# A streaming encoder on eight cores: new order tables and PSUM banks for an unchanged program

## The chip, the cores and the metric

One Trainium2 chip, all 8 cores. Each core runs the same program on its own prompt (2048 frames) and four short samples (16 frames each). The metric is the device time in microseconds of the slowest core.

## What is computed

Two layers over a stream of width 1024. Cut to what matters:

```python
def ab_layer(h, ...):                     # layer 0
    z = rms_norm(h, norm_g) @ w_in        # q, k, v, gate a, conv inputs, gate b, beta, alpha
    o_a = swa(q, k, v, sinks) * silu(a_g)             # window: own chunk of 64 and the two before it
    c = silu(causal_conv(b_qkv, conv_hist, conv_w))   # four taps
    o_b, s_new = gated_delta_rule(bq, bk, bv, beta, g, s0, chunk)
    o_b = rms_norm(o_b, o_norm) * silu(b_g)
    y = h + concatenate([o_a, o_b]) @ w_out

def pool_layer(h, ...):                   # layer 1
    u, gate = split(rms_norm(h, norm_g) @ w_in)
    pooled = trailing_means(u, (2, 4, 8, 16)) - u
    mixed = einsum('btgc,gcd->btgd', pooled, w_grp) * scale
    y = h + (mixed * silu(gate)) @ w_out
```

The prompt starts from empty states. The samples start from a key and value cache, four delta-rule states and short histories, all of them loaded. Outputs are both `y`, the last keys and values, the delta-rule states and the last rows of the convolution and of the pooled stream.

## The kernel before

**Tiles and units.** Tile 0 is the core's sample rows (64), tiles 1 to 16 are 128 frames each of the prompt. The delta rule works on units: unit 0 is tile 0, unit u holds tiles 2u-1 and 2u. Layer 1 takes the tiles in the places q = 0 to 16, the prompt's first, the samples last.

**Weights.** Layer 0's input projection stands in `Wab` in seven groups (c0, c1, c2 for the convolution's inputs, q, kv, and the gates ag and bg). GpSimd's queue loads them from L1804 on, in this order, together with the samples' caches and the masks. Layer 1's weights go to the same place: `WL(0)` to `WL(3)` (L1772) bring the input projection's four parts, each once the last use of what stood there is over (`PC` of unit 8, and `PQ` of tile 16). `WL(4)` (L1775, L1777) brings the group map and the output projection after the last gate `G.16.1`, and `WL(6)` (L1780, L1781) the band matrices. `WO` loads layer 0's output projection.

**Steps.** Each engine's program is a list of steps, each a small function of the same name on every engine that takes part. Those that matter here:

- `NB.t` transposes the normed tile; `PC.u.c.j` projects 128 channels of a unit for the convolution (8 matmuls of 259 columns, L620; `chan` at L596 for unit 0); `CA.u.c.b` runs the taps (first on ScalarE, L1075, three more on VectorE, L1315, or L1313 for unit 0) and `CB.u.c.b` the SiLU, whose results SyncE's queue stores (L1871) and `RI` reads back for a later unit.
- `PQ.t`, `PK.t` project queries, keys and values (`toks`, L601), `PN` norms them; `AT`, `AS`, `AV`, `AC` are the attention of a tile; `G.t.a` is a gate (32 matmuls, L596); `AC` on SyncE's queue stores the gated result and gate b, `CI` and `GI` read them back.
- `MX`, `MY`, `MZ`, `MW` find a bound for the samples' scores: VectorE squares the key cache (L1605), TensorE transposes and spreads the maximum (L1027, L1034).
- `DT`, `DY1` to `DY3`, `DG`, `DK`, `L1`, `LR.u.m`, `LX.u.m`, `LC1`, `LC2`, `DW` prepare a unit of the delta rule (norms, decays, a triangular inverse by levels m = 2 to 32); `KD` is GpSimd's part. `SA` and `SB` carry the state over the tiles, `ON`, `OB`, `OC` norm and gate the result; `SW`, `SK`, `SO` do the same for the four samples.
- `O.t.n` is half n of layer 0's output projection (8 matmuls, L943). VectorE adds the residual in `hx[n]` (L1552). SyncE's queue then stores the sum to `hd` (L1932), waits until it has landed, and loads the residual of the next tile into the same `hx[n]` (L1906).
- `E1.q`, `EN`, `E2.q` norm and transpose a tile of layer 1, `EU`, `EG` project it, `EP` pools, `EM` maps, `EO` projects out. On SyncE's queue `E1.0` waits for all of layer 0's uses of the buffers that it writes and for tiles 1 to 3 in `hd` (both halves), and then loads these three (L1943).

**What sets the order.** `ORDER_PE`, `ORDER_ACT`, `ORDER_DVE`, `ORDER_POOL` and `ORDER_SP` (L49 to L223) are written out; each engine works through its table in order and stops at a step whose semaphores are not there yet. The numbers behind the colon in `ORDER_PE` are the PSUM banks of a step. The waits belong to the steps and hold for any order.

The waits at the handover to layer 1, on SyncE's queue:

```python
e.dma_start(out=h_rows(t)[:, n * 512:(n + 1) * 512], in_=hx[n][0:size(t), :]).then_inc(st_h[n], 16)
if t + 1 < NTL:
    e.wait_ge(st_h[n], 16 * (t + 1))
    res_in(t + 1, n)
```

Of the kernel before, what the change touches and what calls it, by code (L numbers as in the profile page):

```python
# [2098 lines left out]
```

## Time and profile before

| | us |
|---|---|
| median of 3 runs | 904.75 (904.24 to 905.07) |
| the profiled execution | 905.8 |
| its span, slowest core (of 896.6 to 904.3) | 904.3 |
| PE busy | 709.3 (78%) |
| DVE busy | 584.1 (65%) |
| ACT busy | 497.6 (55%) |
| POOL busy | 224.4 (25%) |

Core 0 is the slowest and the one that the rows are from. The profiled execution took 905.8 us, of which the span from the first to the last instruction is 904.3. PE is TensorE's matmuls, DVE VectorE, ACT ScalarE, POOL GpSimd, SP SyncE, which issues most of the transfers. Times in rows are microseconds from the span's start.

### The profile page before, as it was taken

The numbers are of one execution on the slowest core, as the hardware profiler recorded it, in microseconds if no ns is written. First come the engines' busy times: TensorE is split into PE (matmuls) and PEld (weight loads), VectorE is DVE, ScalarE is ACT, GpSimd is POOL, SyncE is SP. The second block draws the span as 40 slices with busy tenths as digits, with TensorE's granted clock in tenths as the row PEclk, the third lists the DMA queues.
The fourth block names the chain that finished last, engine by engine and source line by source line (L and its number), as shares of the span: only waits on it lengthen the run. The fifth ranks groups of instructions, "written<-read, shape, count | busy, mean of one in ns | idle before, by whom it ended". The sixth has DMA issues, their size and how long they took to land.

```text
span 904.3 us, 25697 instructions; the slowest of 8 cores (896.6 to 904.3 us)
## 1 busy us (share of the span) xinstructions
PE 709.3 (78%) x8531; PEld 502.3 (56%) x8611; DVE 584.1 (65%) x1336; ACT 497.6 (55%) x983; POOL 224.4 (25%) x287
## 2 busy tenths in 40 slices
...
GB/s 158 185 162 55 48 38 101 124 91 83 41 120 37 76 30 136 75 41 89 43 72 123 130 126 178 177 54 95 78 117 154 120 117 54 134 84 108 121 63 47
DMA packets 39829, 87.83 MB, mean 97 GB/s; under 512 B 7503, under 2 KB 12879, under 8 KB 37910
## 3 DMA queue, kind: packets, MB, share of 16 engines
q1 hardware_dynamic: 35222, 68.01, 23.8%
...
## 4 chain that ended last, share of the span: by engine, by line
PE 43%; DVE 16%; DMA 16%; issue 13%; ACT 7%; POOL 3%; SPq 1%; DVEq 1%; ACTq 0%; POOLq 0%
PE psb L601 13%; PE psb L596 9%; DVE t_EA L1315 7%; DMA hd<-t_hx 5%; PE psb L620 5%; PE psb L943 4%; DMA t_cf<-cf 3%; DMA t_EA<-hd 3%; DMA rd<-t_EA 2%; PE psb L751 1%; DMA yp<-t_EA 1%; PE psb L1008 1%; DVE t_EA L1323 1%; ACT t_EA L1123 1%; ACT t_EA L1075 1%
## 5 line engine op out<-in xcount | busy, mean ns | idle before, releaser
L601 PE MATMUL psb<-t_Wab,t_EA 128*128 128x512 bf16 (+3 forms) x778 | 174.0, 369 | 12.2 <-DVE t_EA L1315 3.1
L1315 DVE SCALAR_TENSOR_TENSOR t_EA<-psb,t_par,t_EA 128x256 f32<-128x256 f32 x288 | 136.4, 481 | 33.0 <-ACT t_EA L1075 11.1
L596 PE MATMUL psb<-t_EA,t_Wab 128*128 128x128 bf16 (+1 forms) x2272 | 138.0, 221 | 4.8 <-DVE t_EA L1315 3.0
L596 PEld LDWEIGHTS psb<-t_EA,t_Wab 128*128 128x128 bf16 x2272 | 129.6, 100 | 8.1 <-issue 6.1
L601 PEld LDWEIGHTS psb<-t_Wab,t_EA 128*128 128x128 bf16 (+1 forms) x816 | 77.3, 100 | 84.2 <-issue 18.9
L620 PE MATMUL psb<-t_EA,t_Wab 128*128 128x259 bf16 x768 | 110.4, 295 | 7.3 <-DVE t_EA L1315 2.2
L620 PEld LDWEIGHTS psb<-t_EA,t_Wab 128*128 128x128 bf16 x768 | 75.9, 104 | 31.8 <-issue 13.9
L1082 ACT ACTIVATE t_EA<-t_EA 128x256 f32<-128x256 f32 (+1 forms) x108 | 42.4, 396 | 48.9 <-DVE t_EA L1313 21.0
L1075 ACT ACTIVATE t_EA<-psb,t_par 128x256 f32<-128x256 f32 x96 | 44.3, 471 | 26.6 <-PE psb L620 25.7
L1585 DVE SCALAR_TENSOR_TENSOR t_EA<-psb,t_scale_h,t_EA 128x128 bf16<-128x128 f32 (+1 forms) x136 | 37.6, 339 | 25.7 <-PE psb L1008 25.5
L1123 ACT ACTIVATE t_EA<-psb,t_negM 128x512 bf16<-128x512 f32 (+2 forms) x72 | 45.4, 655 | 14.1 <-PE psb L678 13.7
L1552 DVE TENSOR_TENSOR t_hx<-psb,t_hx 128x512 f32<-128x512 f32 (+1 forms) x34 | 23.2, 687 | 42.1 <-DMA t_hx<-xp 26.3
L1656 POOL TENSOR_TENSOR t_r<-t_r,t_half 128x10 f32<-128x10 f32 (+1 forms) x17 | 33.6, 1979 | 61.8 <-DVE t_r L1330 61.8
L943 PE MATMUL psb<-t_Woab,t_catA 128*128 128x512 bf16 (+1 forms) x122 | 33.7, 394 | 10.9 <-DMA t_catA<-cd 7.8
L1574 DVE SCALAR_TENSOR_TENSOR t_EA<-t_tg,psb 128x512 bf16<-128x512 f32 (+1 forms) x34 | 22.7, 668 | 29.1 <-ACT t_tg L1274 29.1
L1323 DVE SCALAR_TENSOR_TENSOR t_EA<-t_EA 128x256 bf16<-128x256 f32 x84 | 35.5, 439 | 5.8 <-ACT t_EA L1082 5.5
L1590 DVE TENSOR_TENSOR t_EA<-psb,t_EA 128x512 f32<-128x512 f32 (+1 forms) x34 | 23.3, 689 | 24.4 <-PE psb L601 24.3
L1475 DVE TENSOR_TENSOR t_R<-psb,t_cb 128x512 bf16<-128x512 f32 (+1 forms) x43 | 28.6, 666 | 11.6 <-PE psb L792 11.4
L943 PE MATMUL psb<-t_Woab,t_catB 128*128 128x512 bf16 (+1 forms) x134 | 35.9, 390 | 0.1
L1258 ACT ACTIVATE t_EA<-psb 128x512 bf16<-128x512 f32 (+1 forms) x34 | 20.1, 592 | 27.9 <-PE psb L601 18.8
L1166 ACT ACTIVATE t_X<-psb 128x512 bf16<-128x512 f32 (+2 forms) x42 | 24.3, 579 | 19.9 <-PE psb L807 19.9
L1274 ACT ACTIVATE t_tg<-psb 128x512 f32<-128x512 f32 (+1 forms) x34 | 19.7, 581 | 28.1 <-PE psb L596 24.7
...
## 6 DMA issues: line engine op xcount, KB each, us to landing
t_hx<-xp SPq DMA_DIRECT2D x32, 256.0 KB, 2.9
hd<-t_hx SPq DMA_DIRECT2D x32, 256.0 KB, 3.0
...
rd<-t_EA SPq DMA_DIRECT2D x21, 256.0 KB, 2.1
cd<-t_EA SPq DMA_DIRECT2D x16, 256.0 KB, 2.3
```

Source lines behind the costliest of these rows:

```text
L596: i = e.matmul(bank[b][:, c * NT:(c + 1) * NT], lhsT=W[:, k, c * 128:(c + 1) * 128], rhs=xT[:, k, 0:NT], start=(k == 0), stop=(k == 7))
L601: i = e.matmul(bank[b][0:NT, 0:n], lhsT=xT[:, k, 0:NT], rhs=W[:, k, 0:n], start=(k == 0), stop=(k == 7))
L620: i = e.matmul(bank[b][:, 0:259], lhsT=W0("c%d" % c)[:, k, j * 128:(j + 1) * 128], rhs=XT[u % 2][:, k, :], start=(k == 0), stop=(k == 7))
L943: i = e.matmul(bank[b][0:size(t), :], lhsT=cat, rhs=WO0[n][:, k, :], start=(k == 0), stop=(k == 7))
L1075: e.activation(out=yv[k % 3], in_=bank[bk][:, 3:259], func=AF.Copy, scale=w).then_inc(act_tap)
L1082: e.activation(out=thv[k % 2][:, 0:W], in_=yv[k % 3][:, 0:W], func=AF.Tanh, scale=0.5).then_inc(act_th)
L1123: e.activation(out=Pt[(n - 1) % 5][0:nk, 0:4 * NT], in_=bank[b][0:nk, 0:4 * NT], func=AF.Exp, scale=0.125, bias=negM[0:nk, v:v + 1]).then_ ...
L1315: e.scalar_tensor_tensor(out=yv[k % 3], in0=bank[bk][:, j:j + 256], scalar=w, in1=yv[k % 3], op0=ALU.mult, op1=ALU.add).then_inc(dve_tap)
L1323: e.scalar_tensor_tensor(out=conv_out(u, c)[:, b, 0:W], in0=th, scalar=1.0, in1=y, op0=ALU.add, op1=ALU.mult).then_inc(dve_silu)
L1475: return e.tensor_tensor(out=out[0:n, 0:64 * th].rearrange("p (t c) -> p t c", t=th), in0=bank[b][0:n, 0:64 * th].rearrange("p (t c) -> p ...
L1585: e.scalar_tensor_tensor(out=mgT[:, ch, 0:NT], in0=bank[b][:, c * NT:(c + 1) * NT], scalar=scale_h[:, ch:ch + 1], in1=gT1[q % 2][:, ch, 0: ...
L1656: e.tensor_tensor(out=r, in0=r, in1=half[0:NT, 0:10], op=ALU.pow).then_inc(pool_r10)
```

## The change

Nothing but the five tables and the banks: the same steps, each with its instructions and waits, in another order on every engine. `ORDER_DVE` is one line longer, so that every line behind it has a number one higher than before. Nearly every line of the tables differs; the first line of `ORDER_PE` and the stretch of `ORDER_SP` about the handover show the kind:

```diff
-NB.0:0 PC.0.0.0:1 NB.1:2 NB.2:3 MX:4 MY:5 PC.1.0.0:6 PC.1.0.1:7 PC.1.0.2:0 PC.1.0.3:1 PC.0.1.0:2 PQ.0:4 PK.0:3 PQ.1:5 PK.1:6
+NB.0:0 PC.0.0.0:1 NB.1:2 NB.2:3 PQ.0:4 PC.1.0.0:5 PC.1.0.1:6 PC.1.0.2:7 PK.0:0 PQ.1:1 PK.1:2 PQ.2:3 PC.1.0.3:5 MX:6 AT.0:7
...
```

On SyncE the steps of unit 8 up to the handover read, before: `CB.8.0.3 PK.16 CI.6 AC.12 CB.8.1.3 O.4.1 AC.13 AC.14 UH.8 O.5.0 GI.8 CB.8.2.3 CI.7 O.5.1 AC.15 AC.16 O.6.0 E1.0`, and now: `CB.8.0.3 AC.12 O.1.0 O.1.1 PK.16 CB.8.1.3 CI.4 AC.13 O.2.0 O.2.1 CB.8.2.3 AC.14 GI.5 GI.6 UH.8 AC.15 CI.5 O.3.0 AC.16 O.3.1 E1.0`. On TensorE, layer 0's steps from `O.5.0` on and `LR.5.2` to `LC2.5` now stand behind `E2.0`; on VectorE and TensorE `MX` and `MY` stand behind the first queries and keys.

On VectorE, at the start of the program, before:

```order
L1299 TENSOR_TENSOR t_EA<-psb,t_par 128x8x64
L1299 TENSOR_TENSOR t_EA<-psb,t_par 128x8x128
L1605 TENSOR_TENSOR t_o<-t_Woab 128x512
L1607 TENSOR_REDUCE t_mtmp<-t_o 128x8
L1609 TENSOR_REDUCE t_mtmp<-t_mtmp 128x1
L1313 SCALAR_TENSOR_TENSOR t_EA<-t_EA,t_par 128x64 x3
L1614 TENSOR_REDUCE t_mtmp<-psb 1x1
L1299 TENSOR_TENSOR t_EA<-psb,t_par 128x8x128
```

and now (L1300 is `NB`, L1314 the taps of unit 0, L1316 those of unit 1, L1324 `CB`, L1331 `PK`, L1606 the first of `MX`):

```order
L1300 TENSOR_TENSOR t_EA<-psb,t_par 128x8x64
L1300 TENSOR_TENSOR t_EA<-psb,t_par 128x8x128
L1314 SCALAR_TENSOR_TENSOR t_EA<-t_EA,t_par 128x64 x9
L1324 SCALAR_TENSOR_TENSOR t_Woab<-t_EA 128x64 x2
L1314 SCALAR_TENSOR_TENSOR t_EA<-t_EA,t_par 128x64 x3
L1324 SCALAR_TENSOR_TENSOR t_Woab<-t_EA 128x64 x2
L1300 TENSOR_TENSOR t_EA<-psb,t_par 128x8x128
L1316 SCALAR_TENSOR_TENSOR t_EA<-psb,t_par,t_EA 128x256 x9
L1324 SCALAR_TENSOR_TENSOR t_qraw<-t_EA 128x256 x2
L1331 TENSOR_REDUCE t_r<-t_EA 64x10
L1324 SCALAR_TENSOR_TENSOR t_qraw<-t_EA 128x256
L1331 TENSOR_REDUCE t_r<-t_EA 128x10
L1606 TENSOR_TENSOR t_o<-t_Woab 128x512
```

The three instructions of `MX` stood ahead of all taps, and now stand behind those of c0, for unit 0 and three quarters of unit 1.

On SyncE's queue, the end of unit 8 and the handover (`hd<-t_hx` is a store of `O`, `t_hx<-xp` its next residual, `rd<-t_EA` a store of `CB`, `cd<-t_EA` one of `AC`, `t_EA<-hd x3` is `E1.0`), before:

```order
L1932 DMA hd<-t_hx1 128x512
L1906 DMA t_hx1<-xp 128x512
L1891 DMA cd<-t_EA 128x1024 x2
L1865 DMA pbc<-t_uhist 128x36
L1932 DMA hd<-t_hx0 128x512
L1906 DMA t_hx0<-xp 128x512
L1897 DMA t_gB0<-cd 128x512
L1871 DMA rd<-t_EA 128x1024
L1903 DMA t_catA1<-cd 128x512
L1932 DMA hd<-t_hx1 128x512
L1906 DMA t_hx1<-xp 128x512
L1891 DMA cd<-t_EA 128x1024 x2
```

and now:

```order
L1872 DMA rd<-t_EA 128x1024
L1892 DMA cd<-t_EA 128x1024
L1898 DMA t_gB1<-cd 128x512
L1898 DMA t_gB0<-cd 128x512
L1866 DMA pbc<-t_uhist 128x36
L1892 DMA cd<-t_EA 128x1024
L1904 DMA t_catA1<-cd 128x512
L1933 DMA hd<-t_hx0 128x512
L1907 DMA t_hx0<-xp 128x512
L1892 DMA cd<-t_EA 128x1024
L1933 DMA hd<-t_hx1 128x512
L1907 DMA t_hx1<-xp 128x512
```

The last store of convolution rows and the stores of gates 14 and 15 now stand ahead of the last two residual stores before `E1.0`, which are those of tile 3; before, they were those of tiles 5 and 6.

On GpSimd, about `WL(4)` and `WL(6)`, before:

```order
L1763 TENSOR_TENSOR t_fo<-t_fo,t_half 128x4
L1775 DMA t_Wab<-wgrp 128x2048
L1777 DMA t_Wab<-woc 128x4096 x2
L1780 DMA t_EA<-bnd 128x1024
L1781 DMA t_EA<-bnd 128x1024
L1742 TENSOR_TENSOR t_Sm<-t_Sm,t_EE 128x512
```

and now:

```order
L1700 TENSOR_TENSOR t_DT<-t_cf,t_tv 128x512 x2
L1708 TENSOR_TENSOR t_kdec1<-t_kG,t_EE 128x512
L1710 TENSOR_TENSOR t_kG<-t_kG,t_EE 128x512
L1689 TENSOR_TENSOR t_rg<-t_cf,t_gg 128x512
L1708 TENSOR_TENSOR t_kdec1<-t_kG,t_EE 128x512
L1710 TENSOR_TENSOR t_kG<-t_kG,t_EE 128x512
L1776 DMA t_Wab<-wgrp 128x2048
L1778 DMA t_Wab<-woc 128x4096 x2
L1719 AFFINE_SELECT t_Bf<-t_Bf 128x512
L1781 DMA t_EA<-bnd 128x1024
```

The loads of layer 1's last weights now stand behind GpSimd's part of unit 5 (`DY3`, `KD`, `DG`).

## Rows read from the trace of the kernel before

**Rows 1.** busy time by stage; columns as its first line says
```profile
core 0: us, PE busy (x) PEld busy (x) DVE busy (x) ACT busy (x) POOL busy (x), PEclk, DMA share, GB/s
...
50.00:75.00 25.00, 17.57 (x129) 11.92 (x131) 20.61 (x70) 10.79 (x34) 5.09 (x6) 0.89 0.65 111
...
192.00:535.50 343.50, 291.00 (x3759) 213.82 (x3794) 288.54 (x676) 242.13 (x494) 97.81 (x102) 0.98 0.28 79
535.50:543.70 8.20, 8.15 (x98) 5.88 (x96) 2.57 (x4) 7.61 (x15) 3.95 (x7) 1.00 1.00 157
543.70:583.80 40.10, 7.10 (x40) 4.32 (x41) 9.26 (x15) 6.83 (x13) 3.67 (x6) 0.54 0.80 181
583.80:591.60 7.80, 7.11 (x41) 4.41 (x42) 2.95 (x6) 6.04 (x10) 1.83 (x3) 0.50 0.44 119
...
860.00:904.30 44.30, 32.12 (x311) 19.11 (x311) 16.97 (x41) 10.03 (x18) 0.78 (x2) 0.94 0.18 56
```

**Rows 2.** timeline of VectorE, start (start us, us, instruction, [idle before <-releaser])
```profile
47.31 0.69 DVE L1605 TENSOR_TENSOR t_o<-t_Woab 128x512 f32<-128x512 f32 x1 [23.69 <-DMA t_cf<-cf]
```

**Rows 3.** timeline of TensorE, start
```profile
32.70 1.01 PE L589 MATMUL psb<-t_cb,t_EA 128*128 128x128 bf16 x8 [10.41 <-ACT t_EA L1054]
49.20 0.58 PE L1027 MATMUL psb<-t_Woab,t_mtmp 128*1 128x128 f32 x2 [15.49 <-DVE t_mtmp L1609]
...
51.73 5.65 PE L620 MATMUL psb<-t_EA,t_Wab 128*128 128x259 bf16 x32 [0.68 <-DVE t_EA L1299]
```

**Rows 4.** line L1806, the seven weight loads of layer 0
```profile
L1806 POOL DMA_DIRECT2D t_Wab<-wab x7: 557/577/596, 2.3 to 12.2; - x7
...
DMA to landing us min/median/max: 13.3/34.5/52.8
```

**Rows 5.** chain of waits, around WO (start us, us, what)
```profile
165.25 17.71 DMA rd<-t_EA
```

**Rows 6.** timeline of VectorE, behind that store
```profile
190.01 0.69 DVE L1364 SCALAR_TENSOR_TENSOR t_EA<-t_tg,psb 128x512 bf16<-128x512 f32 x1 [3.17 <-DMA cd<-t_EA]
```

**Rows 7.** timeline of SyncE's queue, handover to layer 1
```profile
525.12 0.63 SPq L1932 DMA_DIRECT2D hd<-t_hx  x1
...
542.68 0.39 SPq L1932 DMA_DIRECT2D hd<-t_hx  x1
...
573.08 1.61 SPq L1943 DMA_DIRECT2D t_EA<-hd  x3
```

**Rows 8.** transfers issued from 523 to 526 us (KB each, us to landing)
```profile
hd<-t_hx SPq DMA_DIRECT2D x1, 256.0 KB, 14.6
```

**Rows 9.** transfers issued from 538 to 543 us
```profile
t_hx<-xp SPq DMA_DIRECT2D x1, 256.0 KB, 13.8
...
hd<-t_hx SPq DMA_DIRECT2D x1, 256.0 KB, 23.8
```

**Rows 10.** line L1932, all stores of `O`
```profile
DMA to landing us min/median/max: 2.0/2.8/23.8
```

**Rows 11.** line L1943, the three loads of `E1.0`
```profile
DMA to landing us min/median/max: 6.5/7.7/8.2
```

**Rows 12.** line L1772, `WL(0)` to `WL(3)`
```profile
DMA to landing us min/median/max: 8.9/10.5/18.2
```

**Rows 13.** timeline of TensorE, handover
```profile
554.49 0.58 PE L877 MATMUL psb<-t_z,t_kdec 128*128 128x128 bf16 x4 [10.77 <-DVE t_hx L1552]
...
583.81 1.01 PE L952 MATMUL psb<-t_cb,t_EA 128*128 128x128 bf16 x8 [10.48 <-ACT t_EA L1249]
...
596.85 1.08 PE L751 MATMUL psb<-t_rg,t_cf 128*128 128x512 f32 x2
```

**Rows 14.** costliest groups, the residual sum (busy us, mean ns)
```profile
L1552 DVE TENSOR_TENSOR t_hx<-psb,t_hx 128x512 f32<-128x512 f32 (+1 forms) x34 | 23.2, 687 | 42.1 <-DMA t_hx<-xp 26.3 <-PE psb L943 15.7
```

**Rows 15.** timeline of GpSimd, `DY3` and the first `KD` of a unit
```profile
594.42 2.04 POOL L1699 TENSOR_TENSOR t_DT<-t_cf,t_tv 128x512 f32<-128x512 f32 x2 [4.44 <-DVE t_tv L1438]
596.42 1.04 POOL L1707 TENSOR_TENSOR t_kdec<-t_kG,t_EE 128x512 bf16<-128x512 bf16 x1
```

More of the change, by code:

```diff
@@ new lines @@
+CB.8.0.3 CB.8.1.0 OB.2.1 CA.8.1.1 CA.8.1.2 AS.14.0.0 CB.8.1.1 AS.14.0.1 CB.8.1.2 PK.16 AS.14.1.0 CA.8.1.3 G.14.0 CA.8.2.0
+CB.8.1.3 CA.8.2.1 G.13.1 CB.8.2.0 CB.8.2.1 OB.3.0 CA.8.2.2 AS.14.1.1 AT.15 CB.8.2.2 G.14.1 AS.15.0.0 AS.15.0.1 AS.15.1.0 CA.8.2.3
+SA.3.1 LX.4.32 LC1.4 AS.15.1.1 CB.8.2.3 LC2.4 G.15.0 AT.16 SB.3.1 ON.3.1 G.16.0 DT.5.0 AS.16.0.0 AS.16.0.1 AS.16.1.0 DT.5.1
+AS.16.1.1 G.15.1 DW.4.0 DY1.5 SA.4.0 DW.4.1 SB.4.0 G.16.1 OB.3.1 DY3.5 SA.4.1 DG.5.0 ON.4.0 DG.5.1 SB.4.1 E1.0 E1.1 ON.4.1 EN.0
@@ L157 @@
+EP.16.1
 """
 ORDER_DVE = """
[L159 to L162 removed]
@@ new lines @@
+CA.5.0.3 CA.5.1.0 CB.5.0.2 CB.5.0.3 DY1.3 PK.9 CB.5.1.0 AC.6 AV.7.0 DY2.3 PN.9 SB.2.0 CA.5.1.1 DY3.3 CA.5.1.2 CA.5.1.3 DG.3.0
+CB.5.1.1 CB.5.1.2 DV.3 DG.3.1 CB.5.1.3 DK.3.0 ON.2.0 DK.3.1 AV.7.1 SA.2.1 L1.3 AV.8.0 LR.3.2 AC.7 G.8.0 AV.8.1 CA.5.2.0 O.0.0
+LR.3.4 SB.2.1 CA.5.2.1 CA.5.2.2 LR.3.8 NB.11 CB.5.2.0 CB.5.2.1 ON.2.1 NB.12 LR.3.16 CB.5.2.2 CA.5.2.3 G.7.1 AV.9.0 LR.3.32
+CA.6.0.0 CA.6.0.1 CB.5.2.3 CB.6.0.0 PK.10 CB.6.0.1 AC.8 G.8.1 AV.9.1 PN.10 CA.6.0.2 CA.6.0.3 CA.6.1.0 DT.4.0 CB.6.0.2 CB.6.0.3
```

320 lines of the change are left out of this document (156 added, 164 removed).

## The prediction

> **What bounds the kernel now.** I read the stages first [rows 1]. In layer 0's middle, 192 to 535.5 us, TensorE is busy 291.0 of 343.5 us and VectorE 288.5, so no single engine holds it; the stretch is a weave of both. After it comes the one large hole: from 543.7 to 583.8 us TensorE works 7.10 us of 40.10 and every other engine under 10. It idles 33.0 us there. In the same stretch the granted clock falls to 0.54, and in the next 7.8 us it is 0.50, that is 1.2 GHz instead of 2.4. The last 44.3 us hold another 12.2 us of idle TensorE.
>
> The timelines of the start come next. VectorE stands for 23.69 us in front of the first instruction of `MX`, until the samples' constants `cf` have landed at 47.3 us [rows 2]. All taps stand behind it in the queue. TensorE then stands 15.49 us for `MX`'s maximum and begins unit 1's convolution channels, 5.65 us for c0, only at 51.73 [rows 3]. The weights came in the meantime: seven loads are issued from 2.3 to 12.2 us at about 0.56 us each, and land 13.3 to 52.8 us after issue, with 34.5 for the middle one [rows 4].
>
> Last I read the handover, in the order of SyncE's queue. `O.5.0` stores at 525.12, `O.5.1` at 542.68, and `E1.0` loads only at 573.08 [rows 7]. `E1.0` needs tiles 1 to 3 alone, but the queue is in order: the stores of tiles 5 and their residual loads stand ahead of it, and each waits until its store has landed. The store at 525 took 14.6 us beside layer 1's weights [rows 8], the residual load 13.8 and the store of 542.68 even 23.8 [rows 9], where the median store of the kernel takes 2.8 [rows 10]. TensorE waits 10.77 us for a residual sum and then 10.48 for `EN` of the first tile of layer 1, which lets `E2.0` begin at 583.81 [rows 13].
>
> **The start.** `MX` moves behind the first taps on VectorE and behind the queries on TensorE. Unit 0's taps and those of unit 1 no longer wait for `cf`. What is late next: TensorE now meets `PQ.0` before unit 1's channels, and that needs the fourth load. With three issues ahead, it is issued at 2.3 + 3 x 0.56 = 4.0 us; with the median landing of 34.5 it is there at 38.5. `PQ.0` on 64 rows takes about 1.7 us (an estimate: eight products like the 1.01 us row at 32.70 and some more [rows 3]), so unit 1's channels begin near 40.2 instead of 51.73: a lead of 11.5 us. VectorE is the busiest engine behind it (20.6 of 25 us from 50 to 75 [rows 1]), and it still has `MX` to do, three to four instructions of the 0.69 us of [rows 2], and must still wait for `cf` if it gets there before 47.3. Some of the lead goes back there and in the samples' stage up to 190 us. Bounds: 0 (all of it is given back where both versions meet the samples' stage) and -11.5. I take **-8**, nearer the full lead, because the stages behind it are filled with work and not with fixed times of arrival.
>
> **Around `WO`.** A store of `CB` issued at 165.25 takes 17.71 us beside that load [rows 5], and VectorE then idles 3.17 us for a store of `cd` behind it [rows 6]. In the new order this store and the first `AC`, `CI` and `GI` stand further ahead. Bounds 0 and -3.2; I take **-1.5**.
>
> **The handover.** Three moves act together. (1) Layer 0's `O.5.0` and later stand behind `E2.0`, so `E1.0` on SyncE's queue waits for `O.3.1` only. (2) `WL(4)` stands on GpSimd's queue behind `DY3` (2.04 us), two `KD` of two times 1.04 and one `DG` (taken like 1.04) [rows 15]: 2.04 + 4 x 1.04 + 1.04 = 7.3 us later than the end of `G.16.1`. (3) TensorE has nothing of units past 5's norms before `E2.0`.
>
> The path that now sets `E2.0`: from the end of `G.16.1` on TensorE a tanh, the gate's product and the residual sum, taken at 0.69 us each [rows 14], 2.1 together; two issues on SyncE's queue, 0.39 and 0.63 [rows 7], 1.0; a store at the median 2.8 [rows 10]; and from the three loads to `E2.0` as before, 583.81 - 573.08 = 10.7 [rows 7, 13], of which the loads themselves are 6.5 to 8.2 [rows 11]. Sum 16.6 us. `E1.0`'s loads would go out 5.9 us after `G.16.1`, about 1.4 us before `WL(4)`: a close race, and I take them to win it. TensorE's cover in these 16.6 us: of the 8.15 us of work in 535.5 to 543.7 [rows 1] about 2.0 are `G.16.1` itself, and `DK`, `DV` and `DG` (1.08 us the pair [rows 13]) of unit 5 add about 3, so 9. Idle 16.6 - 9 = 7.6, say 8.
>
> Behind `E2.0` the work of layer 0 that was put off meets the weights that are now late: the store of `O.4.0` and the next residual load run beside `WL(4)` and may take up to 23.8 us [rows 9], while TensorE has layer 1's `EU` and layer 0's norms to do. I put 6 us of stall there (between 0 and the 10.77 that such a residual cost before [rows 13]). The clock: 7.10 and 7.11 us of matmuls ran at half clock [rows 1], worth 7 us; with a hole of 8 instead of 33 I give 5 of them back. Together 33 - 8 - 6 + 5 = 24, so **-24**. Bounds: if `E1.0`'s loads go out beside `WL(4)` and take 23.8 instead of 6.5, 17.3 less, which leaves -7; if nothing stalls behind `E2.0` and the clock never falls, -32.
>
> A rule of the Trainium skill bears on this, page "DMA: Bandwidth & Descriptors", section "Queues, rings and completion order": each DMA engine takes turns between the queue rows that have work, a packet at a time, so that a small transfer on SyncE's queue would share with the weights on GpSimd's and not stand behind them. By the trace that is not what a store beside weights costs: 14.6 and 23.8 us against 2.8 [rows 8 to 10], five and eight times, not two. By the rule alone the sum would be that of rival B.
>
> **Unit 8.** Before, four O steps stood between `WL(0)` and the handover (`O.4.1`, `O.5.0`, `O.5.1`, `O.6.0`). Now there are seven (`O.1.0` to `O.3.1` and `O.0.1` ahead), each a store, a wait for its landing and a load in one queue, with the stores of gates and convolution rows behind them. `WL(0)` to `WL(3)` land 8.9 to 18.2 us after issue [rows 12]. One of the stores (`O.2.1`) meets them as `O.5.0` did, 14.6 - 2.8 = 11.8 us over the median [rows 8, 10]. What waits for SyncE there are the gates' loads `CI` and `GI`; TensorE has the rest of unit 8 to cover. Bounds 0 and +14.6; I take **+4.5**.
>
> **The end.** The last tile's `EP`, `EM` and `EO` are ordered anew, in a stretch with 12.2 us of idle time, most of it a chain that the order can't shorten: **-1**, between -4 and +2.
>
> The other moves (a good 17 us of TensorE's work put off from layer 0 to layer 1, new banks) I cost at nothing: they are covered by the idle 52 us of TensorE in the middle stage. If that cover is gone because banks come free later, it costs some us of the main case's range.
>
> **Sum**: -8 - 1.5 - 24 + 4.5 - 1 = -30. From the profiled execution's 905.8 that gives 875.8. The median of the runs, 904.75, lies 1.05 us below that execution, so I forecast 874.7, rounded to **875**.
>
> **Rivals.**
> *A, half the gain.* Either the start's 8 us are given back (883), or `WL(4)` goes out first and `E1.0`'s loads take 17.3 us more (892). For it: the race has a margin of 1.4 us, and a lead at the start has often a fixed meeting point, here the samples' key cache. Against: the queue of GpSimd has 7.3 us of work ahead of `WL(4)`, all of it behind VectorE's `tv`. 883 to 892, chance 0.25.
>
> *B, transfers share.* If stores beside weights take at most twice 2.8 us, neither the 6 us behind `E2.0` nor the 4.5 us of unit 8 arise: 875 - 10.5 = 864.5. For it: most stores, also in stretches with weights, take about the median. Against: [rows 8, 9]. Chance 0.13.
>
> *C, slower: SyncE's queue is the bound.* The seven O steps in unit 8 are caught behind `WL(0)` to `WL(3)` one after the other, each by 11.8 us, and the gates' loads, `AC.16` and `O.3.1` move back with them. Without my 4.5 the sum is -34.5. Three stores caught cost 35.4: 905.8 + 0.9 - 1.05 = 905.7, no change; the fourth makes it 917.5. It is thus slower from the third on. For it: nine transfers of this queue in a row, all in order, and four weight loads of up to 18.2 us. Against: `WL(0)` to `WL(3)` go out at four separate times and each is over in a median of 10.5 us [rows 12], so that few stores can meet them. Chance of slower 0.09, of no change 0.03.
>
> **How the numbers follow.** The forecast case (868 to 884) has 0.50, A 0.25, B 0.13, C 0.12 with its even case. A measurement of this kernel can tell about 0.2%, 1.8 us. A, B and the forecast are all faster by more: 0.88. No change 0.03, slower 0.09. The range leaves out C and the far half of B: 861 to 894.
>
> **What the profile after should show.** Unit 1's first channels at about 40 us, and no wait of VectorE for `cf` before the taps; `MX` near 50. The three loads of `E1.0` issued before `WL(4)`, landing in 6 to 9 us; `E2.0` some 17 us after the end of `G.16.1`; no stretch of 40 us with TensorE under 10 us busy, and a granted clock at half for much less than 48 us. In unit 8 one store of `O` over 10 us, and the others near 3. The forecast is wrong if the hole only moves: if TensorE idles over 20 us before `E2.0` or behind it, or if several stores in unit 8 land late.

## The result and the profile after

The changed kernel takes 879.3 us (median of the new runs) against 904.6 for the kernel before; the ratio is 0.9718, with a 95% interval of 0.9699 to 0.9737. That is 25.5 us less at 904.75. One of the changed kernel's four executions took 920.3 us, with the cores of one die at a granted clock of 0.81 to 0.83, and the ratios leave such executions out. The forecast was 875 with a range of 861 to 894. The sum was near, and two of its terms were far off in opposite directions.

First the eight cores: span and mean granted clock of each in the profile after.

```profile
core 0: 871.6 us, clock 0.938
core 1: 856.4 us, clock 0.943
core 2: 849.0 us, clock 0.951
core 3: 869.7 us, clock 0.938
core 4: 877.6 us, clock 0.935
core 5: 855.3 us, clock 0.944
core 6: 846.6 us, clock 0.960
core 7: 859.6 us, clock 0.947
```

Before, the cores lay within 7.7 us of each other. Now they lie 31.0 us apart, from 846.6 (core 6) to 877.6 (core 4). All of them run the same program on data of the same shape, so something is decided differently from core to core. The metric takes core 4.

To see where the time went I cut both kernels at the same steps: the first channels of unit 2, those of unit 3, the end of `G.16.1`, the start of `E2.0`, the end. Of the kernel before, core 0:

```profile
core 0: us, PE busy (x) PEld busy (x) DVE busy (x) ACT busy (x) POOL busy (x), PEclk, DMA share, GB/s
0.00:116.30 116.30, 51.36 (x479) 37.26 (x482) 53.52 (x161) 49.34 (x115) 31.14 (x65) 0.92 0.64 122
116.30:195.00 78.70, 57.12 (x640) 40.81 (x642) 55.16 (x118) 35.52 (x71) 26.09 (x30) 0.74 0.43 92
195.00:537.60 342.60, 290.52 (x3791) 214.77 (x3824) 286.91 (x674) 243.69 (x498) 97.17 (x101) 0.98 0.28 79
537.60:583.80 46.20, 13.15 (x102) 8.22 (x102) 11.14 (x18) 12.39 (x23) 7.49 (x12) 0.60 0.82 177
583.80:904.30 320.50, 297.18 (x3528) 201.26 (x3568) 177.35 (x365) 156.70 (x279) 62.56 (x82) 0.98 0.30 97
```

And of the changed kernel, core 4:

```profile
0.00:104.60 104.60, 54.87 (x497) 37.47 (x501) 52.21 (x159) 48.22 (x110) 28.17 (x60) 0.90 0.69 131
104.60:177.70 73.10, 51.99 (x528) 36.50 (x534) 56.11 (x127) 40.77 (x81) 33.27 (x35) 0.85 0.27 82
177.70:504.90 327.20, 279.47 (x3544) 209.25 (x3576) 274.10 (x642) 228.52 (x467) 82.54 (x86) 0.93 0.29 78
504.90:543.30 38.40, 9.06 (x87) 5.43 (x84) 12.79 (x24) 10.20 (x19) 13.42 (x20) 0.71 0.86 193
543.30:877.60 334.30, 312.68 (x3875) 211.81 (x3920) 190.46 (x387) 169.16 (x308) 68.14 (x88) 0.99 0.32 105
```

The number to read is the stretch less TensorE's busy time. Up to unit 2's channels TensorE idled 116.30 - 51.36 = 64.9 us, and now 104.60 - 54.87 = 49.7: 15.2 less, although it does 3.5 us more work in it. From unit 2 to unit 3 it is 21.6 and now 21.1. From unit 3 to `G.16.1` it is 52.1 and now 47.7, so 4.4 less. In the hole between `G.16.1` and `E2.0` it is 33.0 and now 29.3: only 3.7 less. Behind `E2.0` it is 23.3 and now 21.6, 1.7 less. With 1.3 us less busy time the sum is 26.8; the spans differ by 26.7. So on the slowest core most of the gain is the start's, and the handover gave little.

The rows of the start, VectorE first and then TensorE, which answer to [rows 2, 3]:

```profile
44.15 0.48 DVE L1316 SCALAR_TENSOR_TENSOR t_EA<-psb,t_par,t_EA 128x256 f32<-128x256 f32 x1 [9.34 <-ACT t_EA L1076]
...
52.46 0.68 DVE L1606 TENSOR_TENSOR t_o<-t_Woab 128x512 f32<-128x512 f32 x1
```

```profile
38.28 3.59 PE L602 MATMUL psb<-t_Wab,t_EA 128*64 128x512 bf16 x8 [4.80 <-DMA t_Wab<-wab]
41.81 3.46 PE L621 MATMUL psb<-t_EA,t_Wab 128*128 128x259 bf16 x24
```

The 23.69 us in front of `MX` are gone. The taps of unit 1 (L1316) begin at 44.15 and `MX` (L1606) follows without a wait at 52.46. TensorE takes the queries at 38.28, as the fourth load lands, and unit 1's channels at 41.81.

Now the handover, on core 4 and then on core 6. Of each: SyncE's queue, GpSimd's first load of `WL(4)`, and the landing times of `E1.0`'s three loads.

```profile
484.77 0.38 SPq L1933 DMA_DIRECT2D hd<-t_hx  x1
502.10 0.33 SPq L1907 DMA_DIRECT2D t_hx<-xp  x1
...
518.24 1.58 SPq L1944 DMA_DIRECT2D t_EA<-hd  x3
```

```profile
513.77 0.64 POOL L1776 DMA_DIRECT2D t_Wab<-wgrp  x1
```

```profile
DMA to landing us min/median/max: 19.6/21.6/23.6
```

```profile
501.23 1.27 SPq L1944 DMA_DIRECT2D t_EA<-hd  x3
```

```profile
502.16 0.64 POOL L1776 DMA_DIRECT2D t_Wab<-wgrp  x1
```

```profile
DMA to landing us min/median/max: 4.7/7.0/11.2
```

On core 4 the store of `O.2.1` was issued at 484.77 and its residual load only at 502.10; in between the queue waited for the landing. `E1.0` comes 4.5 us behind `WL(4)`, and its loads take 20 to 24 us. On core 6 `E1.0` goes out 0.9 us ahead of `WL(4)` and its loads take 5 to 11. What it is worth is seen in core 6's stretches for the hole and behind it:

```profile
493.30:511.70 18.40, 8.94 (x87) 5.40 (x84) 12.82 (x24) 10.23 (x19) 13.44 (x20) 0.93 0.70 200
511.70:846.60 334.90, 317.44 (x3920) 211.75 (x3920) 190.13 (x387) 169.23 (x308) 68.13 (x88) 0.99 0.37 112
```

Core 6 idles 18.40 - 8.94 = 9.5 us in the hole where core 4 idles 29.3. All eight cores of this one execution, in us (columns: landing time of `O.2.1`'s store; issue of `E1.0`, and of `WL(4)`, after the end of `G.16.1`; longest landing of `E1.0`'s loads; start of `E2.0` after the end of `G.16.1`):

```
core  O.2.1  E1.0 issued  WL(4) issued  E1.0 landing  E2.0
0     13.9      10.0          8.9           22.9       34.2
1     13.8       9.0          8.9           22.2       27.1
2     10.4       7.6          8.9            7.3       16.2
3     16.3      13.4          8.9           24.7       39.7
4     17.3      13.3          8.9           23.6       38.4
5      5.1       7.5          8.9            8.1       16.7
6      6.0       7.9          8.9           11.2       18.4
7     12.6       8.7          8.9           15.4       20.6
```

`WL(4)` comes at the same 8.9 us everywhere. Where `E1.0` is a microsecond or more ahead of it, the slowest of the three loads lands in 7 to 11 us; where it is level or behind, in 22 to 25; core 7, 0.2 us ahead, lies between. And `E1.0` is late where `O.2.1`'s store took 12.6 us or more. What TensorE waits for at `E2.0` on core 4 shows in its timeline:

```profile
541.07 0.64 PE L781 MATMUL psb<-t_cb,t_Bf 64*64 64x64 bf16 x16 [22.69 <-POOL t_Bf L1719]
```

L781 is `L1.5`. It waits for a product of GpSimd (L1719, `DK.5.1`), which stands behind GpSimd's own `E1.0`, and that one for the loads.

### The profile page after: what moved, and what is told of

Same layout as the page of the kernel before. It is cut to its first block, busy times and chain, and to the rows that moved or that the text cites. A ratio compares the mean times of both kernels' runs of the same rounds, so it can differ in the third digit from the quotient of the medians.

```text
span 877.6 us, 25690 instructions; the slowest of 8 cores (846.6 to 877.6 us)
## 1 busy us (share of the span) xinstructions
PE 708.1 (81%) x8524; PEld 500.5 (57%) x8611; DVE 585.7 (67%) x1336; ACT 496.9 (57%) x983; POOL 225.5 (26%) x287
## 3 DMA queue, kind: packets, MB, share of 16 engines
q1 hardware_dynamic: 35222, 68.01, 23.8%
## 4 chain that ended last, share of the span: by engine, by line
PE 49%; DVE 17%; issue 13%; DMA 11%; ACT 5%; POOL 2%; DVEq 1%; SPq 1%; ACTq 0%; POOLq 0%
PE psb L602 15%; PE psb L597 7%; DVE t_EA L1316 7%; PE psb L621 6%; PE psb L944 4%; DMA hd<-t_hx 4%; DMA t_Wab<-wab 4%; DMA t_EA<-hd 3%; PE psb L793 2%; DVE t_EA L1324 2%; PE psb L1009 1%; PE psb L752 1%; PE psb L808 1%; PE psb L953 1%; PE psb L813 1%
## 5 line engine op out<-in xcount | busy, mean ns | idle before, releaser
L602 PE MATMUL psb<-t_Wab,t_EA 128*128 128x512 bf16 (+3 forms) x775 | 173.6, 371 | 21.1 <-DMA t_Wab<-wab 4.8
L1316 DVE SCALAR_TENSOR_TENSOR t_EA<-psb,t_par,t_EA 128x256 f32<-128x256 f32 x288 | 136.0, 481 | 38.8 <-ACT t_EA L1076 17.7
L597 PE MATMUL psb<-t_EA,t_Wab 128*128 128x128 bf16 (+1 forms) x2272 | 134.0, 217 | 5.2 <-DVE t_gA L1365 1.5
L621 PE MATMUL psb<-t_EA,t_Wab 128*128 128x259 bf16 x768 | 116.2, 304 | 11.0 <-DVE t_EA L1316 3.1
L1083 ACT ACTIVATE t_EA<-t_EA 128x256 f32<-128x256 f32 (+1 forms) x108 | 42.1, 396 | 28.0 <-DVE t_EA L1316 11.2
L1124 ACT ACTIVATE t_EA<-psb,t_negM 128x512 bf16<-128x512 f32 (+2 forms) x72 | 45.9, 653 | 16.4 <-PE psb L679 16.0
L1743 POOL TENSOR_TENSOR t_Sm<-t_Sm,t_EE 128x512 f32<-128x512 f32 x15 | 15.7, 1046 | 138.9 <-ACT t_Sbf L1212 138.7
L1586 DVE SCALAR_TENSOR_TENSOR t_EA<-psb,t_scale_h,t_EA 128x128 bf16<-128x128 f32 (+1 forms) x136 | 37.3, 338 | 17.3 <-PE psb L1009 17.3
L1259 ACT ACTIVATE t_EA<-psb 128x512 bf16<-128x512 f32 (+1 forms) x34 | 20.2, 595 | 44.6 <-PE psb L602 37.1
L1553 DVE TENSOR_TENSOR t_hx<-psb,t_hx 128x512 f32<-128x512 f32 (+1 forms) x34 | 23.3, 686 | 31.3 <-PE psb L944 19.0
L1324 DVE SCALAR_TENSOR_TENSOR t_EA<-t_EA 128x256 bf16<-128x256 f32 x84 | 36.6, 457 | 1.9 <-ACT t_EA L1083 1.5
L1275 ACT ACTIVATE t_tg<-psb 128x512 f32<-128x512 f32 (+1 forms) x34 | 19.7, 583 | 31.9 <-PE psb L597 31.8
L1664 POOL TENSOR_SCALAR t_rst<-t_st 128x1 f32<-128x1 f32 (+1 forms) x17 | 3.8, 223 | 128.8 <-ACT t_EA L1245 128.4
L1300 DVE TENSOR_TENSOR t_EA<-psb,t_par 128x1024 bf16<-128x1024 bf16 (+1 forms) x17 | 20.0, 1188 | 24.5 <-PE psb L590 24.3
```

The lines of the kernel that those rows point to most:

```text
L597: i = e.matmul(bank[b][:, c * NT:(c + 1) * NT], lhsT=W[:, k, c * 128:(c + 1) * 128], rhs=xT[:, k, 0:NT], start=(k == 0), stop=(k == 7))
L602: i = e.matmul(bank[b][0:NT, 0:n], lhsT=xT[:, k, 0:NT], rhs=W[:, k, 0:n], start=(k == 0), stop=(k == 7))
L621: i = e.matmul(bank[b][:, 0:259], lhsT=W0("c%d" % c)[:, k, j * 128:(j + 1) * 128], rhs=XT[u % 2][:, k, :], start=(k == 0), stop=(k == 7))
L1083: e.activation(out=thv[k % 2][:, 0:W], in_=yv[k % 3][:, 0:W], func=AF.Tanh, scale=0.5).then_inc(act_th)
L1124: e.activation(out=Pt[(n - 1) % 5][0:nk, 0:4 * NT], in_=bank[b][0:nk, 0:4 * NT], func=AF.Exp, scale=0.125, bias=negM[0:nk, v:v + 1]).then_ ...
L1316: e.scalar_tensor_tensor(out=yv[k % 3], in0=bank[bk][:, j:j + 256], scalar=w, in1=yv[k % 3], op0=ALU.mult, op1=ALU.add).then_inc(dve_tap)
```

## The experiments

Twelve kernels ran. The times that follow are ratios to the kernel before on the same chip, with the 95% interval, since the kernel before itself came out between 903.7 and 905.9 from chip to chip. Differences in microseconds are ratios times 904.75.

**wl4_late: the race taken away.** In `ORDER_POOL` of the changed kernel:

```diff
-DY3.5 KD.5.0 DG.5.0 KD.5.1 WL.4 DK.5.0 WL.6 E1.0 DK.5.1 E1.1
+DY3.5 KD.5.0 DG.5.0 KD.5.1 DK.5.0 E1.0 WL.4 WL.6 DK.5.1 E1.1
```

> The changed kernel, with WL(4) and WL(6) moved on GpSimd's queue behind its step E1.0, so that the three loads of E1.0 can no longer meet them. Theory 'a race': in the changed kernel the cores on which E1.0's loads go out later than or level with WL(4) (0, 1, 3, 4) see them land after 23 to 26 us and E2.0 27 to 40 us after G.16.1, the others (2, 5, 6) after 8 to 12 and 16 to 18 us. Without the race all cores should land E1.0 in under 12 us, the hole of the slowest core shrinks from 38 to about 24 us, the slowest core ends near 862 and the time is about 863 (860 to 868). Rival 'weights are then late': the output projection and band matrices arrive after EP.0 and EM.0 want them and TensorE gives the gain back there: 873 to 880.

863.57 us, 0.9559 (0.9516 to 0.9601), with the cores between 845.3 and 860.3. `E1.0`'s loads land within 6.2 to 8.2 us on all eight, and `E2.0` starts 18.4 to 24.4 us after `G.16.1` instead of 16.2 to 39.7. The landing on the slowest core (2), and what TensorE then still waits for:

```profile
DMA to landing us min/median/max: 5.3/6.8/7.7
```

```profile
523.84 0.63 PE L781 MATMUL psb<-t_cb,t_Bf 64*64 64x64 bf16 x16 [6.15 <-POOL t_Bf L1719]
```

The theory of the race holds. `O.2.1`'s store is still slow on five cores (12.8 to 16.6 us) and `E1.0` goes out up to 12.6 us behind `G.16.1`, but it no longer meets `WL(4)`. The late weights cost nothing that shows: behind `E2.0` core 2 idles 15.9 us, where core 6 of the changed kernel idled 334.90 - 317.44 = 17.5. The row of L781 says what is next, `DK.5.1` behind `WL(4)`'s issues on GpSimd.

**wl4_early: the race lost by all.** In `ORDER_POOL`:

```diff
-DY2.5 SA.4.1 DY3.5 KD.5.0 DG.5.0 KD.5.1 WL.4 DK.5.0 WL.6 E1.0
+DY2.5 WL.4 WL.6 SA.4.1 DY3.5 KD.5.0 DG.5.0 KD.5.1 DK.5.0 E1.0
```

> The changed kernel, with WL(4) and WL(6) moved forward on GpSimd's queue, right behind DY2 of unit 5 and ahead of SA, DY3, KD and DG of it. Theory 'a race': now all eight cores lose it, E1.0's loads take over 18 us everywhere and the spans, which lay between 846.6 and 877.6, close up: the fastest core over 862, the slowest 872 to 880 and the time within 1% of 879. If the spread of the cores has another cause, cores 2, 5 and 6 still end near 847 to 857.

880.26 us, 0.9717 (0.9671 to 0.9764), cores from 865.7 to 876.8, holes of 31.9 to 37.7 us on all. The time and the spread came as expected, the path did not: the loads of `E1.0`, expected at over 18 us, land in under 9. It is `O.3.1`'s store, just ahead of them in the queue, that takes 18 to 21 us on every core. The weights catch the transfer that is there, and `E1.0` waits for it.

**mx_first: the start undone on VectorE.** In `ORDER_DVE`, where `MX` also goes from its place behind `PK.1`:

```diff
-NB.0 NB.1 CA.0.0.0 CA.0.0.1 CA.0.0.2
+NB.0 NB.1 MX CA.0.0.0 CA.0.0.1 CA.0.0.2
```

> The changed kernel, with the first step of the key bound (MX) on VectorE alone put back ahead of all taps, where it waits for the samples' constants until 47 us; TensorE keeps the new order. Theory: this wait was most of the start's gain. Unit 2's first channels, at 104.6 us after the change and 116.3 before, move back by 7 to 12 us and the time is 886 to 892. Rival: the gain at the start came from TensorE's order (queries before channels), or fades in the samples' stage: under 3 us, 879 to 882.

894.44 us, 0.9899 (0.9863 to 0.9935): 16.4 us slower than the changed kernel, more than either theory said. VectorE's wait, and TensorE's:

```profile
46.03 0.69 DVE L1606 TENSOR_TENSOR t_o<-t_Woab 128x512 f32<-128x512 f32 x1 [22.21 <-DMA t_cf<-cf]
```

```profile
56.63 1.01 PE L590 MATMUL psb<-t_cb,t_EA 128*128 128x128 bf16 x8 [34.15 <-ACT t_EA L1055]
```

The one step moved brings back the wait for `cf` (22.21 us) and with it TensorE's (34.15 us, `NB.2` behind it), and what is lost by unit 2's channels, 17.1 us on core 4 (104.6 to 121.7), is still lost at the end.

**before_start: the start alone.** On the kernel before. VectorE has `MX MY MZ` behind `CB.1.0.0`, ScalarE `MW` behind `CA.1.0.3`, and on TensorE:

```diff
-NB.2:3 MX:4 MY:5 PC.1.0.0:6 PC.1.0.1:7 PC.1.0.2:0 PC.1.0.3:1
+NB.2:3 PC.1.0.0:6 PC.1.0.1:7 PC.1.0.2:0 MX:4 MY:5 PC.1.0.3:1
```

> The kernel before with the start alone redone: on VectorE MX, MY and MZ behind the first taps of unit 0 and three quarters of unit 1's, on TensorE MX and MY behind the first three channels of unit 1; all else as before. Theory: the gain of the start stands alone and lasts: unit 2's channels start 9 to 13 us earlier, G.16.1 too, and the time is 888 to 895. Rival: without the rest of the new order the lead is eaten in the samples' stage: less than 5 us, over 899.

899.55 us, 0.9933 (0.9908 to 0.9959): 6.1 us. The time is the rival's (over 899), the gain a little more than the rival's 5 and less than the theory's. TensorE at the start, core 2:

```profile
37.13 4.89 PE L621 MATMUL psb<-t_EA,t_Wab 128*128 128x259 bf16 x24 [4.21 <-DVE t_EA L1300]
47.98 0.59 PE L1028 MATMUL psb<-t_Woab,t_mtmp 128*1 128x128 f32 x2 [5.96 <-DVE t_mtmp L1610]
```

Unit 1's channels begin at 37.13, earlier than in the changed kernel, but then TensorE stands 5.96 us for `MX` with the queries still behind it (`PQ.0` at 53 us against 38). Unit 2's channels begin at 105.7 to 108.8 us over the eight cores (113.0 to 116.3 before), `G.16.1` ends 8.9 us earlier (mean of eight cores), and 6.1 us are left at the end. So the lead isn't eaten in the samples' stage, as the rival had it, but it is smaller than in the changed kernel. The queries ahead of `MX`, which this kernel lacks, could explain the difference; that was not tried by itself.

**before_wl4_late: the weights alone.** On the kernel before, in `ORDER_POOL`:

```diff
-SA.4.1 ON.4.0 WL.4 WL.6 SA.5.0 ON.4.1 SA.5.1 E1.0 E1.1 E1.2
+SA.4.1 ON.4.0 SA.5.0 ON.4.1 SA.5.1 E1.0 WL.4 WL.6 E1.1 E1.2
```

> The kernel before, with WL(4) and WL(6) alone moved behind GpSimd's step E1.0. Theory 'the queue pays': O.5.1's store (23.8 us before) and the residual load (13.8) lose their neighbour, E1.0's loads go out 18 to 25 us earlier, the hole of 39 to 46 us shrinks to 20 to 26, the time is 882 to 888. Rival: SyncE's queue still holds E1.0 behind O.5.0 to O.6.0 and what TensorE has in front of E2.0 (LX, DT, SA of unit 5) is late for other reasons: over 895.

891.62 us, 0.9865 (0.9811 to 0.9919): 12.2 us, between the theory's 882 to 888 and the rival's 895. The hole shrank as forecast, to 22.4 to 24.7 us from 38.7 to 46.1; the stretches of the hole and behind it on core 1:

```profile
535.70:560.40 24.70, 12.53 (x104) 7.62 (x101) 11.16 (x18) 12.32 (x22) 5.41 (x8) 0.75 0.69 210
560.40:888.20 327.80, 302.70 (x3568) 202.93 (x3568) 177.32 (x365) 156.95 (x279) 64.54 (x87) 0.96 0.34 104
```

The stretch behind `E2.0` is 7.3 us longer than before (327.80 against 320.50): 25.1 us of idle time against 23.3, and 5.5 us more of busy time, at a granted clock of 0.96 against 0.98. That is how part of the shorter hole is given back. This one move takes half of the changed kernel's gain.

**before_both: the two together.**

> before_start and before_wl4_late together, on the kernel before. Theory: the two parts lie in different stages and add: 5.2 and 13.1 us, 884 to 889. Rival: the lead of the start and the shorter hole meet the same later wait: 889 to 893.

886.28 us, 0.9762 (0.9714 to 0.981): 21.5 us against 6.1 + 12.2 = 18.3 for the parts. They add, within the intervals (that of the two together is 17.2 to 25.9 us). A handful of steps moved in the old tables makes most of what the full new order makes.

**w2k: smaller pieces.** Why does a 256 KB store take 17 us? The transfers of the changed kernel on core 4 from 484 to 502 us, by kind (packets, MB, share of the DMA engines) and by issue:

```profile
q0 software_dynamic: 288, 2.10, 70.1%
q1 hardware_dynamic: 288, 0.52, 9.8%
...
hd<-t_hx SPq DMA_DIRECT2D x1, 256.0 KB, 17.3
```

2.10 MB in 288 packets of GpSimd's queue are 7.3 KB each, against 1.8 KB each for SyncE's. The two loads `WL(2)` and `WL(3)` went out just ahead of the store:

```profile
483.81 1.12 POOL L1773 DMA_DIRECT2D t_Wab<-wic  x2 [15.43 <-PE psb L621]
```

The store, issued at 484.77, takes as long as the two together: it landed 0.2 us behind `WL(3)`. The edit splits every weight load by columns:

```diff
-e.dma_start(out=Wab[:, 4096 * part:4096 * (part + 1)], in_=wic[:, 4096 * part:4096 * (part + 1)]).then_inc(
+for i in range(4 * part, 4 * part + 4):
+    e.dma_start(out=Wab[:, 1024 * i:1024 * (i + 1)], in_=wic[:, 1024 * i:1024 * (i + 1)]).then_inc(
```

> The changed kernel, with each 1 MB load of layer 1's weights issued as four loads of 1024 columns (2 KB per row in place of 8 KB), the group map as two; same bytes, same place, same waits but for the count. Theory 'turns by packet': a DMA engine gives each queue one packet in turn, and the store's packets of 1 to 2 KB stand against packets of 8 KB of the weights; with 2 KB ones the store of O.2.1 should take 5 to 8 us instead of 17, E1.0's loads 10 to 15 instead of 23 to 25, O.4.0's store 6 to 12 instead of 23, and the time 862 to 872. Rival 'one after the other': the transfer stands behind what was queued first whatever its pieces: the same 14 to 25 us and 878 to 882. GpSimd pays 3 more issues a load, about 1.7 us.

866.51 us, 0.9567 (0.9513 to 0.9622), as the theory said. `O.2.1`'s store takes 3.2 to 5.4 us on all cores, `E1.0`'s loads 7.8 to 12.2, though `WL(4)` still goes out at 8.9 us, and the holes are 18.5 to 21.1 us. The same kinds of rows as above, core 5, 482 to 492 us, with packets of 0.88 MB / 477 = 1.8 KB, and then the issue of the eight pieces of `WL(2)` and `WL(3)` beside that of the store:

```profile
q0 software_dynamic: 477, 0.88, 70.3%
...
hd<-t_hx SPq DMA_DIRECT2D x1, 256.0 KB, 5.3
```

```profile
482.22 4.30 POOL L1774 DMA_DIRECT2D t_Wab<-wic  x8 [15.44 <-PE psb L621]
```

```profile
482.22 0.38 SPq L1936 DMA_DIRECT2D hd<-t_hx  x1
```

The last two rows leave the theory without proof. The store goes out level with the first piece here, and so on every core: at most 0.05 us behind it, and 0.2 to 0.6 us ahead of it on six, where in the changed kernel it was up to 2.3 us behind `WL(2)`. `E1.0` goes out ahead of `WL(4)` on all eight as well, by 0.1 to 1.6 us. Both races were won, so the short store doesn't show what a store behind small pieces takes. Why they were won is seen in part: `O.2.0`'s store, whose landing the queue awaits first, took 2.0 to 2.4 us against 2.0 to 4.6, and `WL(2)` went out 2.8 to 4.4 us behind that store's issue against 2.1 to 2.8. A store that is behind the pieces is that of `O.4.0`, 0.2 to 2.0 us behind the first of `WL(4)`: 10.7 to 16.7 us, against 20.2 to 25.6 in the changed kernel and 6 to 12 expected.

**rows32: the same size, the old row length.** Each load in four of 32 rows with their whole 8 KB:

```diff
+for i in range(0, 128, 32):
+    e.dma_start(out=Wab[i:i + 32, 4096 * part:4096 * (part + 1)], in_=wic[i:i + 32, 4096 * part:4096 * (part + 1)]).then_inc(
```

> As w2k, each 1 MB load of layer 1's weights in four transfers, but cut by rows: 32 rows with their full 8 KB each, the group map in two of 64 rows. It tells apart what shortened O.2.1's store and E1.0's loads in w2k. Theory 'length of the row piece': the pieces are 8 KB again, so O.2.1's store takes 10 to 17 us on the cores that issue it behind WL(2), E1.0's loads over 20 us behind WL(4), and the time is 876 to 882. Rival 'size of the transfer': a queue is served one transfer's share at a time, so 256 KB transfers of either cut let the store in: 4 to 7 us, E1.0's loads 9 to 14, 864 to 869.

865.01 us, 0.9587 (0.951 to 0.9663), the rival's time. `O.2.1`'s store takes 3.0 to 5.7 us on six cores and 11.7 and 12.5 on the other two; `E1.0`'s loads land in 8.5 to 17.9. But on the six the store went out ahead of the first piece of `WL(2)` or at most 0.1 us behind it, and on the two 0.7 us behind. So on this store the order of issue decides again, and that four separate transfers let it in is not shown. Two other transfers tell the cuts apart. `O.4.0`'s store, behind the first piece of `WL(4)` on every core, took 17.1 to 23.8 us here and 10.7 to 16.7 in w2k: the cut by columns is what shortens it, four transfers with the old row length do little. `E1.0`'s loads, where they went out 0.02 and 0.15 us behind `WL(4)`, landed in 14.5 and 17.9, against 22.2 for 0.1 us behind in the changed kernel, so there this cut helps too.

**wl23_late: all weights behind the race.** In `ORDER_POOL`, against wl4_late:

```diff
-PK.16 WL.2 WL.3 SA.4.0
+PK.16 SA.4.0
...
-E1.0 WL.4 WL.6 DK.5.1
+E1.0 WL.2 WL.3 WL.4 WL.6 DK.5.1
```

> As wl4_late, with WL(2) and WL(3), the gate half of layer 1's input projection, moved behind GpSimd's E1.0 too, in the order WL(2), WL(3), WL(4), WL(6). Theory 'packets': nothing stands beside O.2.1's store now, which takes under 4 us on all cores instead of 4.6 to 16.6, so E1.0's loads go out 5 to 8 us behind G.16.1's end (against 7.4 to 12.5) and the hole is 16 to 18 us on all cores instead of 18 to 24; but 5.5 MB then come behind E1.0, so EG.0.0 and above all EP.0.0 and EM.0.0 are likely to wait: 863 to 872. Rival: TensorE has enough of layer 0 to do: 857 to 861.

877.06 us, 0.969 (0.9658 to 0.9722), slower than wl4_late by 11.9 us and slower than both expectations (863 to 872 and 857 to 861). `O.2.1`'s store is short at last (2.9 to 4.9 us) and `E1.0` goes out at 7.0 to 7.5 us, yet the hole stays at 19.2 to 20.7. TensorE, core 2:

```profile
520.57 0.64 PE L781 MATMUL psb<-t_cb,t_Bf 64*64 64x64 bf16 x16 [8.74 <-POOL t_Bf L1719]
...
556.11 0.27 PE L984 MATMUL psb<-t_EA 128*128 128x128 bf16 x1 [14.21 <-DMA t_EA<-bnd]
```

The first row is the wait for `DK.5.1` again, the second is new: 14.21 us for the band matrices, the last in GpSimd's queue. Moving weights late has a limit, and here it lies between the 3 MB of wl4_late and the 5 MB of this kernel.

**late_w2k, dk_first, dk_w2k: the rest of the hole.** late_w2k is wl4_late and w2k together. dk_first is wl4_late with one more step moved in `ORDER_POOL`, and dk_w2k has both edits.

```diff
-DK.5.0 E1.0 WL.4 WL.6 DK.5.1 E1.1
+DK.5.0 DK.5.1 E1.0 WL.4 WL.6 E1.1
```

> wl4_late and w2k together. Theory: with WL(4) out of the way of E1.0's loads, 2 KB packets still shorten O.2.1's store (16.6 to 5 us) and so bring E1.0's loads forward on the cores that were last (6, 1); the hole is 17 to 20 us on all cores and the time 857 to 861. Rival: both cure the same wait and add nothing together: 862 to 866.

868.63 us, 0.9601 (0.9564 to 0.9638): no gain over wl4_late, and outside both expectations. The holes are 21.7 to 27.1 us. `O.2.1`'s store took 2.2 to 6.8 us on seven cores. On core 5 it went out 1.86 us behind the first of the small pieces (the first two rows, GpSimd's and SyncE's; the third is the load that awaits the landing):

```profile
478.94 4.30 POOL L1774 DMA_DIRECT2D t_Wab<-wic  x8 [15.43 <-PE psb L621]
```

```profile
480.80 1.25 SPq L1936 DMA_DIRECT2D hd<-t_hx  x1
495.08 0.33 SPq L1910 DMA_DIRECT2D t_hx<-xp  x1
```

It took 14.2 us. At 2.3 us behind whole 1 MB loads it took 13.8 and 16.3 (cores 1 and 3 of the changed kernel), so small pieces don't let this store in. Only just behind the pieces is it shorter: 6.8 and 6.7 us at 0.3 us behind (core 3 here, core 5 of dk_w2k), against 10.4 and 12.3 behind whole loads (core 2 of the changed kernel, core 4 of dk_first).

> As wl4_late, and GpSimd's DK.5.1 (the mask product that TensorE's L1.5 waits for, L1719) put ahead of its E1.0 instead of behind WL(6). In wl4_late TensorE stood 6 us for it right before E2.0, with WL(4)'s 2.7 us of issues on GpSimd in between. Theory: the hole shrinks by 2 to 3 us on every core and the time by as much: 860 to 862. Rival: E2.0 then waits for the first tile's norm instead, which ends at the same time: 863 to 864.

862.55 us, 0.9527 (0.95 to 0.9553). The holes are 16.3 to 21.3 us, 2.0 us less on average, but the interval overlaps that of wl4_late: the hole is shorter, a faster time is not shown, which leaves theory and rival open. TensorE at `E2.0` and `E2.1` (core 0):

```profile
523.98 0.61 PE L953 MATMUL psb<-t_cb,t_EA 128*128 128x128 bf16 x8 [4.36 <-ACT t_EA L1250]
...
526.87 1.01 PE L953 MATMUL psb<-t_cb,t_EA 128*128 128x128 bf16 x8 [1.60 <-ACT t_EA L1250]
```

TensorE now waits for the norm of the first tile and then of the second, whose part on GpSimd (`E1.1`) stands behind `WL(4)`.

> dk_first and the 2 KB loads of layer 1's weights together. late_w2k came out 5 us slower than wl4_late, with O.2.1's store short on seven cores: E2.0 followed the landing of E1.0's loads by 6 to 8 us instead of 2 to 5. Theory: GpSimd's ten issues of WL(4) took 5.4 us ahead of DK.5.1, and TensorE waited for them; with DK.5.1 ahead the loss goes and the time is 857 to 861. Rival: small packets are slower elsewhere too (the weights land later, more issues): 864 to 869.

868.54 us, 0.958 (0.9537 to 0.9623). The theory fell, the time is the rival's. The hole is as short as in dk_first (16.6 to 20.1 us), and the second wait of the same pair is three times as long (core 1):

```profile
529.00 1.01 PE L953 MATMUL psb<-t_cb,t_EA 128*128 128x128 bf16 x8 [5.42 <-ACT t_EA L1250]
...
535.38 1.01 PE L953 MATMUL psb<-t_cb,t_EA 128*128 128x128 bf16 x8 [4.81 <-ACT t_EA L1250]
```

Ten issues of `WL(4)` instead of three take 5.3 us of GpSimd ahead of `E1.1`, and the late `WL(4)` has already made the gain that the small transfers could pay with. That these 5.3 us are the whole loss is not shown.

## Why the prediction was right, and where it was wrong

**The start, -8.** It did what was written: unit 1's channels at 41.8 (said: 40), `MX` at 52.5 without a wait (said: near 50). The size was wrong. I let 3.5 us of the lead fade in the samples' stage, and it grew: 11.7 us at unit 2's channels, 17.3 at unit 3's, the `WO` region included. Of the 17.3 us 15.7 are idle time of TensorE, for 9.5 in the two terms together; the other 1.6 are busy time. mx_first takes 16.4 us back for the first step alone. The bound of -11.5 was too tight as well. It counted only when unit 1's channels start, and not that the queries and keys are then done too; that this is the rest of the gain is my reading, and before_start, which lacks that part and gains 6.1 us, fits it. Rival A's first half (the start's gain given back) is refuted.

**The handover, -24.** The prediction named a sign of being wrong, over 20 us of idle TensorE before `E2.0`, and it came on cores 0, 3 and 4 (29.3 us on core 4). On cores 2, 5 and 6 the working holds nearly to the number: `E2.0` 16.2 to 18.4 us behind `G.16.1` (said: 16.6), loads of 7.3 to 11.2 us. On the core that sets the time it does not: 38.4 us, and 3.7 us of idle time saved, with the granted clock in the hole up from 0.60 to 0.71. The step that failed is "I take them to win it", with `E1.0`'s loads forecast at 5.9 us after `G.16.1` and `WL(4)` at 7.3. Measured, `WL(4)` goes out at 8.9 and `E1.0` at 7.5 to 7.9 where nothing held the queue, which keeps a margin of 1.0 to 1.4 us, but at 13.3 on core 4. What held it was in the text, as the price of unit 8: `O.2.1`'s store beside `WL(2)` and `WL(3)`. I priced the store where it stands and did not add it to the path of the race, which is in the same queue. This was rival A's second half, priced at 17.3 us; wl4_late, which removes the meeting with `WL(4)`, is 14.4 us faster.

**The stall behind `E2.0`, 6 us within the -24.** `O.4.0`'s store did take 20 to 26 us on all cores, but TensorE did not wait for it; idle time behind `E2.0` fell by 1.7 us. There was enough of layer 1 and of unit 5 to do.

**Unit 8, +4.5.** No such cost shows in unit 8 itself. The store was slow as said (17.3 us, said: 14.6), on five cores over 12 us and on two at 5 to 6, and its price came 30 us later.

**`WO`, the end, and what I costed at nothing.** The second stretch, where `WO` lies, lost 0.5 us of idle time (said: 1.5). From `EO.14.0` on the idle time is the same 9.3 and 9.4 us (said: -1). The long middle of layer 0, at nothing in the sum, lost 4.4 us.

**The sum.** In TensorE's idle time, start and `WO` gave 15.7 us for 9.5, the middle 4.4 for nothing, unit 8 nothing for a cost of 4.5, the end nothing for 1, and the handover with the work behind it 5.4 and 1.3 of busy time, 6.7 for 24. That is 6.2 + 4.4 + 4.5 - 1 - 17.3 = 3.2 us less than the 30 forecast. The range held because the lost race stood in it as a bound (-7). That the middle value came within 5 us is luck, since two large errors cancel.

**Rival B (transfers share).** By the trace of the changed kernel it is wrong, as was said: a store issued behind two 1 MB loads lands with them. Over the five kernels with 1 MB loads in this place (the changed one, wl4_late, wl4_early, mx_first, dk_first), sixteen stores of `O.2.1` went out 0.1 us or more behind `WL(3)`, and each landed 0.2 to 0.5 us behind it. The Trainium skill, page "DMA: Bandwidth & Descriptors", section "Queues, rings and completion order", has each DMA engine drain a whole packet of several descriptors from one queue before it turns to the next. I had used the rule as if a turn were small. Sixteen stores that come out with the load ahead of them do not look like small turns, and what a turn is made of no run here shows. w2k and rows32 make no case for the rival either, because in them the short stores were not behind the weights. **Rival C** (the queue as the bound, slower) had the right mechanism and too many stores: one was caught, not three.
